# Input transposes, first norm and input projection of a decoder step in one program, the norm taken token-major

**Profiler page.** One profiled execution on the slowest core, in us unless ns is written; L12 is line 12 of the kernel. 1 busy time (PEld: TensorE's weight loads), 2 busy tenths in 40 slices (PEclk: granted clock), 3 DMA queues, 4 the chain that ended last, 5 costly groups with the idle time before them and its releaser, 6 DMA issues. The chain is left out here.

```text
span 1989.5 us, 36214 instructions
## 1 busy us (share of the span) xinstructions
PE 1807.9 (91%) x15763; PEld 1717.3 (86%) x15763; DVE 859.3 (43%) x1664; ACT 519.5 (26%) x890; POOL 690.6 (35%) x272
## 2 busy tenths in 40 slices
PE   4999798856896699979999999999999999999997
PEld 3897687734794579879999999999999999999997
DVE  3233367523265634357553035544245555205521
ACT  3203344412124212233222122232223222112211
POOL 1410000000130020026655355665656556436541
PEclk8887779878897899979999999999999999999999
DMA  5330140042221010022222222132222222232222
GB/s 156 85 55 12 42 139 30 6 143 75 65 75 30 11 45 4 3 67 85 77 75 78 91 85 85 56 94 85 85 85 85 85 85 72 80 99 69 77 78 74
DMA packets 158366, 140.89 MB, mean 71 GB/s; under 512 B 17196, under 2 KB 153928, under 8 KB 157824
## 3 DMA queue, kind: packets, MB, share of 16 engines
q1 hardware_dynamic: 158208, 138.58, 23.3%
HBM read 132.66 MB, written 10.02 MB: 72 GB/s over the span
## 5 line engine op out<-in xcount | busy, mean ns | idle before, releaser
L270 POOL TENSOR_TENSOR w_lo<-w_raw,w_hi 128x2048 fp32r<-128x2048 f32 (+2 forms) x109 | 459.3, 4214 | 916.3 <-ACT w_hi L264 916.1
L309 PE MATMUL ps<-h_hi,w_hi 128*128 128x288 f32 x2016 | 434.1, 296 | 0.0
L309 PE MATMUL ps<-h_hi,w_lo 128*128 128x288 f32 x2016 | 433.4, 296 | 0.0
L309 PE MATMUL ps<-h_lo,w_hi 128*128 128x288 f32 x2016 | 433.3, 296 | 0.0
L264 ACT ACTIVATE w_hi<-w_raw 128x2048 fp32r<-128x2048 f32 (+2 forms) x109 | 190.0, 1743 | 522.7 <-PE ps L309 461.1
L309 PEld LDWEIGHTS ps<-h_hi,w_hi 128*128 128x128 f32 x2016 | 324.2, 189 | 0.3
L309 PEld LDWEIGHTS ps<-h_hi,w_lo 128*128 128x128 f32 x2016 | 324.1, 189 | 0.0
L309 PEld LDWEIGHTS ps<-h_lo,w_hi 128*128 128x128 f32 x2016 | 323.9, 189 | 0.0
L309 PE MATMUL ps<-g_lo,w_hi 128*128 128x288 f32 x704 | 151.0, 295 | 0.0
L309 PE MATMUL ps<-g_hi,w_lo 128*128 128x288 f32 x704 | 151.0, 295 | 0.0
L309 PE MATMUL ps<-g_hi,w_hi 128*128 128x288 f32 x704 | 151.0, 295 | 0.0
(11 more groups left out here) (488 smaller groups left out, 2855.9 us busy)
## 6 DMA issues: line engine op xcount, KB each, us to landing
w_raw<-in_ffn_up SPq DMA_DIRECT2D x44, 1024.0 KB, 5.1
w_raw<-in_w_in_even SPq DMA_DIRECT2D x12, 1024.0 KB, 5.5
w_raw<-in_ffn_down SPq DMA_DIRECT2D x16, 768.0 KB, 4.8
w_raw<-in_w_in_odd SPq DMA_DIRECT2D x12, 1024.0 KB, 5.1
w_raw<-in_ffn_down SPq DMA_DIRECT2D x16, 640.0 KB, 4.4
BT<-rv SPq DMA_DIRECT2D x8, 520.0 KB, 3.6
seg<-in_cache_cmp_kv SPq DMA_DIRECT2D x32, 128.0 KB
kv_rows<-in_cache_slc_kv SPq DMA_DIRECT2D x32, 128.0 KB, 2.1
```

Source lines behind the costliest of these rows:

```text
L270: pool.tensor_tensor(slab_view(wlo[slot], st), slab_view(raw[slot], st), slab_view(whi[slot], st).bitcast(F32), ALU.subtract).then_inc(w_l ...
L309: last = pe.matmul(ps[:, bank + 2 * j + half, 0:HT], w[slot][:, c:c + 128], x[:, xs + t, half * HT:(half + 1) * HT], start=(t == 0 and n = ...
```

**Old kernel.**

| what | value |
|---|---|
| median of three timed runs | 2003.34 us |
| profiled execution's own time | 1991.24 us |
| its span | 1989.5 us |
| TensorE matmul busy | 1807.9 us, 91% of the span, 15763 matmuls |
| VectorE, ScalarE, GpSimd busy | 43%, 26%, 35% |
| mean granted TensorE clock | 0.932 of full speed |

**Reference program.**

```python
def rms_norm(x, g):
    xf = x.astype(jnp.float32)
    y = xf * lax.rsqrt(jnp.mean(xf * xf, axis=-1, keepdims=True) + RMS_EPS)
    return (y * g.astype(jnp.float32)).astype(x.dtype)
...
        h = rms_norm(x, P['norm_mix'][l])
...
    z = jnp.einsum('btd,de->bte', h, P['w_in_even'][li])
```

**Patch.** The first two programs are gone, and their work stands in the third. x arrives in five tiles of 128 tokens with a semaphore each. TensorE transposes each raw tile as it lands, for `xT`; ScalarE squares the raw tile with a running sum along its row, so that the mean square of a token is one number per partition; after the root and the reciprocal of a 128 x 5 tile ScalarE scales tile after tile (`scaled`), TensorE transposes the scaled tile (40 transposes more, in place of 32 products with ones), VectorE multiplies by the gain while it evicts, ScalarE rounds to the high half and VectorE alone subtracts for the low half. Slab 0 then walks the token tiles, and each waits for its own tile of 128 tokens. The twelve small tables are loaded by 30 transfers that are issued behind the load of slab 2, and transposed between slabs 2 and 3 and between 3 and 4. The 16 loads of cache pages are issued behind those transfers.

```diff
-        with nc.Block() as block:
-            @block.sync
-            def _(sp):
-                sp.dma_start(ident[:, :], k["ident"]).then_inc(consts_in, 16)
-                for t in range(4):
-                    sp.dma_start(xin[:, t, :], a["x_prompt"][0, 128 * t:128 * t + 128, :]).then_inc(x_in, 16)
-                sp.dma_start(xin[0:NS, 4, :], a["x_sample"].rearrange("b t d -> (b t) d")).then_inc(x_in, 16)
-                loads_after(sp, 0)
-                def row_load(dst, src):
-                    sp.dma_start(dst, src).then_inc(small_in, 16)
...
-            @block.tensor
-            def _(pe):
-                pe.wait_ge(consts_in, 16)
-                pe.wait_ge(x_in, 80)
-                for n in range(10):
-                    t, c = n // 2, n % 2
-                    w = 128 if t < 4 else NS
-                    if n >= 4:
-                        pe.wait_ge(start_ev, n - 3)
-                    for q in range(4):
-                        last = pe.transpose(ps[:, n % 4, 128 * q:128 * q + w],
-                                            xin[0:w, t, (4 * c + q) * 128:(4 * c + q + 1) * 128], ident[0:w, 0:w])
-                    last.then_inc(x_tiles, 1)
-                pe.wait_ge(small_in, 16 * (11 + 2 + 1 + 16))
-                for n, (src, r, dst) in enumerate(jobs):
-                    if n >= 4:
...
                 g = st["base"] + p * m + q
                 slot = (st["base"] + q) % 2
                 wait_banks(pe, st, p, q, m)
@@ -998,9 +817,9 @@
                 W = st["width"]
                 for tok in range(5):
                     out = ps[:, 4 * (q % 2) + tok // 2, 256 * (tok % 2):256 * (tok % 2) + W]
+                    if before is not None:
+                        before(tok)
                     for t in range(KT):
-                        if ready is not None and tok == 0:
-                            ready(pe, t)
                         for n, (w, x) in enumerate(((whi, hhi), (whi, hlo), (wlo, hhi))):
                             last = pe.matmul(out, x[:, t, 128 * tok:128 * tok + 128], w[slot][:, t * W:t * W + W],
...
+            XIN0 = TB + 4 * 2 * 8 * 290
+            xin = [at("x_in", [128, D], F32, XIN0 + 4 * D * n) for n in range(4)] + [at("x_in", [128, D], F32, EQ)]
+            xs = [at("x_scaled", [128, D], F32, ZQ + 4 * D * n) for n in range(5)]
+            xsq = at("x_square", [128, D], F32, ZQ + 4 * D * 5)
+            hf = [at("hf", [128, 4, 128], F32, MIX + 4 * 4 * T + 2048 * n) for n in range(4)]
+            rm = Region(MIX)
+            gain_row, gain0 = rm.take("gain_row", [KT, 128]), rm.take("gain_mix", [128, KT])
...
                 @block.sync
                 def _(sp):
+                    sp.dma_start(ident[:, :], k["ident"]).then_inc(ident_in, 16)
+                    for t in range(4):
+                        sp.dma_start(xin[t][:, :], a["x_prompt"][0, 128 * t:128 * t + 128, :]).then_inc(x_in[t], 16)
+                    sp.dma_start(xin[4][0:NS, :], a["x_sample"].rearrange("b t d -> (b t) d")).then_inc(x_in[4], 16)
+                    sp.dma_start(gain_row[:, :], a["norm_mix"][0].rearrange("(c p) -> c p", p=128)).then_inc(gain_in, 16)
+                    loads_after(sp, 0)
                     sp.dma_start(pt[:, :], a["page_table"].rearrange("(o b) n -> o (b n)", o=1)).then_inc(pt_in, 16)
                     sp.dma_start(onehot[:, :], k["onehot"]).then_inc(rel_in, 16)
                     sp.dma_start(masked[:, :], k["masked"]).then_inc(rel_in, 16)
+                    sp.dma_start(relb[:, :], a["rel_bias"]).then_inc(rel_in, 16)
                     sp.dma_start(flip[:, :], k["flip"]).then_inc(n_in, 16)
                     load_slab(sp, st_nsa, 0, 2, 2)
...
+                                row_load(rows_st[l][n][44 * h:44 * h + 44, :],
+                                         a["state_ffn_conv"][2 * n + h, l].rearrange("k (c p) -> (k c) p", p=128))
                     sp.wait_ge(pt_in, 16)
+                    sp.wait_ge(xs_ready, 5)
+                    sp.wait_ge(xt_ps, 10)
                     load_pages(sp, 0)
-                    sp.wait_ge(h_lo_ready, KT - len(DVE_LO))
-                    sp.wait_ge(h_lo_dve, len(DVE_LO))
-                    sp.dma_start(relb[:, :], a["rel_bias"]).then_inc(rel_in, 16)
+                    sp.wait_ge(h_lo_ready, 10)
...
                 @block.scalar
                 def _(act):
-                    nrm["act"](act)
+                    act.wait_ge(cleared, 1)
+                    for t in range(5):
+                        w = widths[t]
+                        act.wait_ge(x_in[t], 16)
+                        if t >= 1:
+                            act.wait_ge(ss_ready, t)
+                        act.activation(xsq[0:w, :], xin[t][0:w, :], ACT.Square, accum_out=xss[0:w, t:t + 1]).then_inc(ss_ready, 1)
+                    split_hi(act, *follow(0))
+                    act.wait_ge(ss_taken, 1)
+                    act.activation(xss[:, :], xss[:, :], ACT.Sqrt).then_inc(std_ready, 1)
+                    def scaled(t):
+                        w = widths[t]
+                        act.activation(xs[t][0:w, :], xin[t][0:w, :], ACT.Copy, scale=xrs[0:w, t:t + 1]).then_inc(xs_ready, 1)
+                    def high(n):
+                        t, c, w = n // 2, n % 2, widths[n // 2]
+                        act.wait_ge(hf_ready, n + 1)
+                        act.copy(hhi[:, 4 * c:4 * c + 4, 128 * t:128 * t + w], hf[n % 4][:, :, 0:w]).then_inc(h_hi_ready, 1)
+                    act.wait_ge(rs_ready, 1)
+                    scaled(0)
+                    scaled(1)
+                    for n in range(10):
+                        high(n)
+                        if n % 2 == 1 and n // 2 + 2 < 5:
+                            scaled(n // 2 + 2)
                     for g in range(1, 4):
                         split_hi(act, *follow(g))
                     head_squares(act, 0)
                     head_root(act, 0)
-                    for g in range(4, 6):
-                        split_hi(act, *follow(g))
+                    def tables_taken(lo, hi):
+                        for n in range(lo, hi):
+                            act.wait_ge(small_t, 4 * (n // 4) + 4)
+                            act.copy(flat(jobs[n][2]), job_place(n)).then_inc(small_ev, 1)
+                    split_hi(act, *follow(4))
+                    tables_taken(0, 8)
+                    split_hi(act, *follow(5))
+                    tables_taken(8, 12)
                     head_squares(act, 1)
                     head_root(act, 1)
                 @block.gpsimd
                 def _(pool):
-                    nrm["pool"](pool)
-                    for g in range(1, 6):
+                    for g in range(6):
                         split_lo(pool, *follow(g))
                 @block.tensor
                 def _(pe):
-                    nrm["pe"](pe)
+                    pe.wait_ge(ident_in, 16)
+                    def halves_of(n, src, done):
+                        t, c, w = n // 2, n % 2, widths[n // 2]
+                        for q in range(4):
+                            last = pe.transpose(ps[:, 4 + n % 4, 128 * q:128 * q + w], src[t][0:w, (4 * c + q) * 128:(4 * c + q + 1) * 128], ident[0:w, 0:w])
+                        last.then_inc(done, 1)
+                    for n in range(10):
+                        if n % 2 == 0:
+                            pe.wait_ge(x_in[n // 2], 16)
+                        if n >= 4:
+                            pe.wait_ge(xt_sb, n - 3)
+                        halves_of(n, xin, xt_ps)
+                    pe.wait_ge(gain_in, 16)
+                    pe.transpose(ps[:, 3, 0:KT], gain_row[:, :], ident[0:KT, 0:KT]).then_inc(gain_ps, 1)
+                    def scaled_tile(t):
+                        pe.wait_ge(xs_ready, t + 1)
+                        for n in (2 * t, 2 * t + 1):
+                            if n < 2:
+                                pe.wait_ge(xt_sb, 9 + n)
+                            elif n < 4:
+                                pe.wait_ge(xt_sb, 10)
+                            else:
+                                pe.wait_ge(hf_ready, n - 3)
+                            halves_of(n, xs, hx_ps)
+                    def token_tile(tok):
+                        if tok == 0:
+                            scaled_tile(0)
+                        if tok < 4:
+                            scaled_tile(tok + 1)
+                        pe.wait_ge(h_lo_ready, 2 * tok + 2)
+                    def table_rows(lo, hi):
+                        pe.wait_ge(small_in, 16 * (11 + 2 + 1 + 16))
+                        for n in range(lo, hi):
+                            if n >= 8:
+                                pe.wait_ge(small_ev, 4)
+                            pe.transpose(job_place(n), jobs[n][0][:, :], ident[0:jobs[n][1], 0:jobs[n][1]]).then_inc(small_t, 1)
                     def bias_rows(n):
@@ -1221,20 +1165,59 @@
                         if n >= 2:
```

(136 more changed lines are left out.)

42 lines of the change are left out of this document (removed).

**Forecast.** The prediction took a serial chain at the head, ahead of slab 0's products, as the bound. Winning 30 us there, less 2 to 3 us for table transposes, gave about 27 us, so 1976 us, 1953 to 1993 in 8 of 10 cases.

**After the run.** New time over old: 0.9855, so faster.

The changed kernel takes 1964.58 us (median of 4 runs, 1960.35 to 1973.50); the kernel before, with a fourth run beside it, 1996.49 us. The ratio is 0.9855 with a 95% interval of 0.9808 to 0.9903: 1.5% faster, about 29 us, inside the range of 1953 to 1993 us. Timed a second time beside other runs of the kernel before it gave 0.9873 (0.9784 to 0.9963), about 25 us. In that second timing one run of the kernel before, 2011.77 us at a granted clock of 0.918, counts as slow and is left out of the ratio.

The account below looks back on a forecast made before the run.

Parts of the forecast that it names:

- all behind slab 0 moves forward by what the head wins: After slab 0, TensorE goes from slab to slab, so time won at the head, 30 us, should move all the rest forward.
- The first product at about 22.5 us: Slab 0: first scaled tile at about 18.5 us, then steps of about 0.7 us; first product at 22.5 instead of 47.1 us.
- VectorE's 20 passes at 0.75 us: Norm at the head: 15 us of passes, last low half near 36 us; slab 0 ends near 42, slab 1's split 41.5 us.
- the table transposes between the slabs: Twelve table transposes moved between later slabs, with their waits, were to give 2 to 3 us of the gain back.
- The road to no gain: Slab 3's load, behind 30 small and 16 page loads, lands 25 us late; TensorE waits, its clock falls: about 2003 us.
- The total: Whole kernel: 30 us won at the head less 2 to 3 us, about 27 us, so 1976 us.

Follow-up runs that it names:

- second trace: The changed kernel run again without any edit, beside other runs of the kernel before: 1972.65 us, ratio 0.9873 (0.9784 to 0.9963).

**Why the prediction came out in its range, and where its steps missed.**

The main cause of the measured gain (ratio 0.9855, 29 us; 0.9873, 25 us when timed again) is that the head of the kernel, the stretch ahead of the end of the first weight slab (slab 0), no longer runs in series. Small tables, mean square and scaling stood one behind the other ahead of slab 0's products, each in its own stretch; now the statistic is taken while x and slab 0 arrive and the tables wait until slab 2 is done. The end of slab 0 moved from 72.0 to 46.0 us (47.0 in a second trace). With the three parts of the order undone in the changed kernel (tables ahead, squares only behind the weights' split, no product before the whole of h is ready) slab 0 ended at 64.8 us: 18 to 19 of 26 us are the order. The other 7 come, as the traces read, from the shorter token-major norm (7.9 us from first square to reciprocal, 15.9 before, of which 1.5 are lost again behind it), and a first square that stands 0.75 us earlier without the two program boundaries; no run changed the form of the norm or the boundaries alone. One at a time, at slab 0's end, the early statistic is worth 8.8 to 9.8 us, the tables behind 8.2 to 9.3, the walk over the token tiles (slab 0 begins on the first tile while the others are still normed) 2.1 to 3.1. By the start of the next program the head gives 24.4 and 21.3 us in two traces; the 25 to 29 us of the timings agree with that only within their intervals (7 to 43 and 19 to 38 us).

- **That all behind slab 0 moves forward by what the head wins** held for the most part: 26.1 us at slab 0, 24.4 at slab 4, 24.4 at the next program; in the second trace 25.0, 20.4 and 21.3.
- **The first product at about 22.5 us** came at 25.5. The step that failed is the start of the scaled tiles' transposes: the first of them was scaled by 19.2 us, but TensorE's program has the wait for slab 0's low half ahead of them, so they began at 20.96 us; and the first 16 took 3.47 us at a granted clock of 0.50 (1.2 GHz), where 8 took 1.03 us at the higher one.
- **That VectorE's 20 passes at 0.75 us set the end of the norm, near 36 us**, failed both ways. The passes start 0.60 us apart when they follow each other: with the walk left out the norm was complete at 33.3 us. With the walk VectorE waits 2.4 us three times for the transposes of a coming tile, which stand behind products on TensorE, while a low half that TensorE needs stands behind that wait; the norm ends at 41.1 us. Slab 0 ended at 46.0 us, not 42, and slab 1's low half was ready at 47.15, not 41.5 us.
- **That the table transposes between the slabs give 2 to 3 us back** was too much: 1.1 us, by the time from slab 2's end to slab 4's with the tables ahead (28.15 us) and behind (29.29).
- **The road to no gain, slab 3's load behind 30 small and 16 page loads landing 25 us late**, was rightly placed and wrongly sized. The load takes 12 to 17 us to land instead of 5.4. In one trace its low half was ready 0.9 us ahead of need, in the other TensorE stood idle for 2.75 us, and its granted clock stayed at 1.00. The next program then started 3.1 us later than in the first trace, 1.0 of which was there at slab 0. The Trainium skill, "DMA: Bandwidth & Descriptors", in the section on queues, rings and completion order, says that on each DMA engine the descriptors of one queue are taken in the order of the ring; the traces agree as far as they go, with a slab of 1 MB issued 1.4 to 1.9 us behind the last of 2 MB of pages landing late.
- **The total**: 27 us off 2003.34 us gave 1976, and the measured 1964.58 lies in the range of 1953 to 1993. By the ratios the gain was 25 to 29 us, by the medians of the first timing 32. Of the 11 us by which 1976 lies above 1964.58, 7 are the start, since with a fourth run the kernel before has a median of 1996.49 us. That the sum came so close is in part luck: the errors of the steps (about 4 us too good at slab 0, 1 to 2 too bad for the tables) partly cancelled.

**What to carry to other kernels.**

At the head of a kernel ask of each wait what it is needed for by the first large product. Here the small tables, moved between later slabs, cost 1.1 us, and the statistic was taken while the first loads were under way; the gap ahead of a TensorE that stayed busy from there on was paid almost in full. When an early step is interleaved with products, look at the order on both engines: put the next tile's transposes ahead of products that do not need them, and a tile's last subtraction ahead of the next tile's multiply (neither was tried here). And when loads are moved ahead of a slab's on one queue, look at the margin of the slab that now comes last.

**What the runs showed of the hardware.**

One later stage, the attention program with the same instructions in every kernel, took 137.0 to 154.8 us in eight traces of kernels that differ only in the head, in step with its mean granted TensorE clock of 0.92 to 0.75. In the first trace of the changed kernel, one of the two slowest, it stood at 0.50 for 30 us, where PE was busy 92 to 100% of the time; in the fastest it was at 1.00 in ten windows of ten microseconds in a row. Such a stage is one source of the spread of the runs, which is at least as large as the change's gain: the kernel before ran from 1977.82 to 2011.77 us in twelve runs.

A slab of 1 MB issued 1.4 to 1.9 us behind the last of 16 page loads on the same queue landed 7.2 to 16.7 us after its issue in seven traces, 7.2 and 12.1 us for two issued at the same distance of 1.4 us; in the kernel before, issued 11 us behind them, it took 5.4 us.

ScalarE's switch to the root's table took 1.28 us, and the root began 1.32 us after the instruction ahead had ended (16.27 to 17.59 us). The Trainium skill, "ScalarE: Activation LUTs", in the section on what a table load costs, has about 1283 ns for the load and 1380 ns more for a drain; the load agrees with the trace, the 1380 ns do not show here (0.02 us passed between the load's end and the root), and the measurement decides.
